# Two-wide streams in the down products, and split passes for the pooled layer's output product

### What does this kernel compute?

```python
# the end of every layer, cut
x = x + (jax.nn.silu(gate) * val) @ w_down                       # layer 1: w_down is 2816 x 1024
def swiglu(h, w_gu, w_down):                                      # layers 2 and 3
    gate, up = jnp.split(h @ w_gu, 2, axis=-1)
    return (jax.nn.silu(gate) * up) @ w_down

def pool_layer(x, mem, ...):
    ...
    grouped = jnp.einsum("bsgc,gcd->bsgd", pooled, w_group).reshape(b, s, POOL_WIDTH) * scale
    mem_out = memory_attention(q_mem, mk, mv)
    x = x + jnp.concatenate([grouped, mem_out], axis=-1) @ w_out  # w_out is 1024 x 1024
    return x + swiglu(rmsnorm(x, norm_ffn), w_gu, w_down)
```

### Which lines change?

The high and the low part of the hidden features come to lie in one tile, `hid`. In a down product the high weights stay loaded for one stream of 512 columns (high part, then low part) that fills the whole bank, and the low weights take 256 columns of the high part into the first half of the bank (`two_wide`). VectorE adds both halves of the bank to x, one after the other. Groups 1 to 3 of `outa` become split products; ScalarE and VectorE make their weights' parts and, in the steps `mh`, those of their input `mixa`. Group 0 stays plain. In the norms that are not in FOLDED (ssm, ffn1, mixb) TensorE sums two products with ones instead of one after a fold. Two small norms of the first layer, with their squares (m5, m6, m7), move to earlier places in the order.

```diff
--- before.py
+++ after.py
@@ -244,6 +244,8 @@
+THREE = [("outa", i) for i in range(1, 4)]
+FOLDED = ("x1", "mem", "mixa", "ffna", "ffnb")
 BRANCHES = ("fox", "mla")
 SOFTMAX = ("fox", "mla", "mema", "memb")
 TICKED = ("xbc", "z", "gate", "brf", "brm")
@@ -292,7 +294,7 @@
     st += [("kt",), ("rope", 0), ("sq", "m3"), ("g", "memkv", 0), ("nm", "m2"), ("kf",), ("rope", 1)]
     st += [("g", "uk", 0), ("nm", "m3"), ("g", "uk", 1), ("sq", "m4"), ("rope", 2)]
     st += [("nm", "m4"), ("sq", "m5"), ("rows",), ("g", "uv", 0), ("g", "uv", 1), ("rope", 3)]
-    st += [("row", "fox", 0), ("row", "fox", 1), ("g", "memkv", 1), ("keep",), ("nm", "m5"), ("sq", "m6")]
+    st += [("nm", "m5"), ("sq", "m6"), ("row", "fox", 0), ("row", "fox", 1), ("g", "memkv", 1), ("keep",)]
     st += [("row", "fox", h) for h in range(2, 6)]
     def starts(heads, t):
@@ -345,6 +347,7 @@
             out += [("L", *h) for h in ends if h[0] in BRANCHES]
             out += [("ev", *g) for g in made]
             out += [("G", *heads[t + 1])] if t + 1 < n else []
+            out += {0: [("nm", "m6"), ("sq", "m7")], 1: [("nm", "m7")]}.get(t, [])
             conv = [g for g in made if g[0] == "xbc"]
             made = [g for g in dense[t] if len(g) == 2 and g[0] in TICKED]
             for g in dense[t]:
@@ -357,7 +360,6 @@
                     if g != made[-1]:
                         out += [("sh", *g), ("sl", *g)]
             out += [("row", "ssd" if t else "fox", h) for h in rows_at.get(t, ())]
-            out += {0: [("nm", "m6"), ("sq", "m7")], 1: [("nm", "m7")]}.get(t, [])
             for i, at in enumerate((26, 28, 30, 33)):
                 if t == at:
                     out += [("hi", "ssm", i), ("sq", "ssm", i)] + ([("ns", "ssm", i)] if i < 3 else [])
@@ -370,8 +372,8 @@
     st += late("mixa", down("1"))
     st += [("g", "qma", 0), ("ns", "mixa", 3), ("nm", "mixa"), ("g", "pool", 2)]
-    pool = [[("g", "pool", 1)], [("g", "pool", 0), ("pl", 0), ("g", "memkv", 2)], [("g", "wg", 2)], [("g", "wg", 1)],
-            [("g", "wg", 0), ("early",)], [("g", "memkv", 3)]]
+    pool = [[("g", "pool", 1)], [("g", "pool", 0), ("pl", 0), ("g", "memkv", 2)], [("g", "wg", 2)], [("g", "wg", 1), ("mh", 2)],
+            [("g", "wg", 0), ("early",), ("mh", 1)], [("mh", 0), ("g", "memkv", 3), ("mh", 3)]]
     st += ticks([("mema", h) for h in range(4)], lambda t: pool[t])
     st += late("ffna", [("g", "outa", n) for n in range(4)]) + [("nm", "ffna"), ("ffn", "a")]
     mixb = late("mixb", down("a"))
@@ -421,7 +423,7 @@
             if key not in load:
                 load[key] = l
                 l += 1
-                if stage in SPLIT or stage[:2] == "up" or stage[:4] == "down":
+                if stage in SPLIT or key in THREE or stage[:2] == "up" or stage[:4] == "down":
                     split[key] = len(split)
             last[key] = g
         g += 1
@@ -614,8 +616,8 @@
         z, zb = zone()
-        hid_hi = zb("hid_hi", [P, NFF, S], F32R)
-        hid_lo = zb("hid_lo", [P, NFF, S], F32R)
+        hid = zb("hid", [P, 2, NFF, S], F32R)
+        hid_hi, hid_lo = hid[:, 0, :, :], hid[:, 1, :, :]
         z.close()
@@ -635,7 +637,9 @@
         mixa = zb("mixa", [P, 8, S])
         padu = zb("padu", [P, 3, 2, 16 + S])
         qma_ = zb("qma_", [P, 2, S])
-        zb("hole5", [P, (2 * NFF - 14) * S - 6 * 16])
+        mixa_h = zb("mixa_h", [P, KC, S], F32R)
+        mixa_l = zb("mixa_l", [P, KC, S], F32R)
+        zb("hole5", [P, (2 * NFF - 30) * S - 6 * 16])
         mem2 = zb("mem2", [P, KC, S])
         z.close()
@@ -937,6 +942,18 @@
                             lhs, rhs = rhs, lhs
                         last = mm(out, lhs, rhs, start=(start and k == 0 and (a, b) == (0, 0)), **kw,
                                   stop=(whole and k == ks[-1] and (a, b) == (1, 0)))
+                return last
+
+            def two_wide(bank, w_of, x2_of, ks, wait=None, whole=True):
+
+
+                main, both = bank[:, 0:S], bank[:, :].rearrange("p (b t) -> p b t", b=2)
+                for k in ks:
+                    if wait is not None:
+                        pe.wait_ge(*wait(k))
+                    mm(both, w_of(0, k), x2_of(k), start=k == 0, stop=False, skip_group_check=True)
+                    last = mm(main, w_of(1, k), x2_of(k)[:, 0, :], start=False, stop=whole and k == ks[-1],
+                              skip_group_check=True)
                 return last
             def staggered(outs, w_of, x_of, first):
@@ -1083,11 +1100,10 @@
                     hidden = lambda k: (up_hid, base + k + 1)
                     for half in range(2):
                         parts = split_parts((stage, 2 * i + half))
-                        last = three(banks[g % RING][:, 0:S],
-                                     lambda a, k: parts[a][:, (k % HALF) * P:(k % HALF + 1) * P],
-                                     lambda a, k: (hid_hi, hid_lo)[a][:, k, :],
-                                     range(half * HALF, (half + 1) * HALF),
-                                     hidden if i == 0 else None, whole=half == 1)
+                        last = two_wide(banks[g % RING],
+                                        lambda a, k: parts[a][:, (k % HALF) * P:(k % HALF + 1) * P],
+                                        lambda k: hid[:, :, k, :], range(half * HALF, (half + 1) * HALF),
+                                        hidden if i == 0 else None, whole=half == 1)
                         if half == 0:
                             last.then_inc(half_done, 1)
                 elif stage == "uq":
@@ -1146,7 +1162,8 @@
                         pe.wait_ge(headed, O_USE["mema", 1] + 1)
                         last = first_out((0, 1, 6, 7))
                     else:
-                        last = feature_major(stage, i, W, KC, 256, two, lambda k: mixa[:, k, :])
+                        pe.wait_ge(mixa_lo, 4)
+                        last = feature3(stage, i, 256, two3, None, (mixa_h, mixa_l))
                 elif stage == "kk":
                     last = feature3(stage, i, 256, two3, after("mixb") if i == 0 else None, (xn2h, xn2l), half)
                 elif stage == "kv":
@@ -1209,7 +1226,13 @@
                         last = mm(b, C("ones"), sqr[:, (2 + c) * S:(3 + c) * S], start=False, stop=(c == 1))
                     last.then_inc(s_done, 1)
                     return
-                pe.wait_ge(folded, n["totals"])
+                if name not in FOLDED:
+                    pe.wait_ge(sq_added, 3 * n["totals"])
+                    product(sums_bank(name)[:, 0:S], [(C("ones"), total[:, c * S:(c + 1) * S]) for c in range(2)])\
+                        .then_inc(s_done, 1)
+                    return
+                n["folded"] += 1
+                pe.wait_ge(folded, n["folded"])
                 mm(sums_bank(name)[:, 0:S], C("ones"), total[:, 0:S], start=True, stop=True).then_inc(s_done, 1)
             def norm_sums(s):
@@ -1775,6 +1798,14 @@
                     splits(GROUP[s[1:]])
                 elif s[0] == "tn":
                     xbc_tanh(s[2])
+                elif s[0] == "mh":
+                    if s[1] == 3:
+                        act.wait_ge(headed, O_USE["mema", 1] + 1)
+                    else:
+                        g = GROUP["wg", s[1]]
+                        act.wait_ge(evacuated[g % RING], g // RING + 1)
+                    A(flat(mixa_h[:, 2 * s[1]:2 * s[1] + 2, :]), flat(mixa[:, 2 * s[1]:2 * s[1] + 2, :]), ACT.Copy)\
+                        .then_inc(mixa_hi, 1)
                 elif s[0] == "rest":
                     act.wait_ge(rest_in, 32)
                     A(expA[:, :], par[:, par_at["A_log"]:par_at["A_log"] + 2 * SSM_H], ACT.Exp, bias=C("zero"))\
@@ -2057,7 +2088,8 @@
                             own(ins)
                 elif stage[:4] == "down":
                     b, free = got(stage, i)
-                    V.tensor_tensor(x[:, i, :], x[:, i, :], b[:, 0:S], ALU.add).then_inc(free, 1)
+                    own(V.tensor_tensor(x[:, i, :], x[:, i, :], b[:, 0:S], ALU.add))
+                    V.tensor_tensor(x[:, i, :], x[:, i, :], b[:, S:2 * S], ALU.add).then_inc(free, 1)
                 elif stage in ("out1", "outa", "outb"):
                     b, free = got(stage, i)
                     stt(pair(x, i), b[:, :], 0.5 if stage == "out1" else 1.0, pair(x, i), ALU.mult, ALU.add)\
@@ -2106,7 +2138,7 @@
                     dve.wait_ge(rstd_ready, n["norms"])
                 V.tensor_tensor(total[:, :], sqr[:, 0:2 * S] if i == 1 else total[:, :],
                                 sqr[:, 0:2 * S] if i == 2 else sqr[:, 2 * S:4 * S], ALU.add).then_inc(sq_added, 1)
-                if i == 3:
+                if i == 3 and name in FOLDED:
                     dve.wait_ge(sq_added, k + 1)
                     V.tensor_tensor(total[:, 0:S], total[:, 0:S], total[:, S:2 * S], ALU.add).then_inc(folded, 1)
@@ -2303,6 +2335,11 @@
                     splits(GROUP[s[1:]])
                 elif s[0] == "fn":
```

(6 more changed lines are left out.)

### What does the profiler show before the change?

One profiled execution on the slowest core, in us unless ns is written; L12 is line 12 of the kernel. 1 busy time (PEld: TensorE's weight loads), 2 busy tenths in 40 slices (PEclk: granted clock), 3 DMA queues, 4 the chain that ended last, 5 costly groups with the idle time before them and its releaser, 6 DMA issues.

```text
span 1111.5 us, 21454 instructions
## 1 busy us (share of the span) xinstructions
PE 1088.2 (98%) x8622; PEld 1039.4 (94%) x8622; DVE 767.8 (69%) x1213; ACT 599.5 (54%) x948; POOL 97.5 (9%) x112
## 2 busy tenths in 40 slices
PE   8999999999999999999999999999999999999997
PEld 8987899999999999999978999999999779999997
DVE  6855898678877999955744677756656446777643
ACT  6675667556646556544423444436657644444353
POOL 0000211055200433200000000000000000000000
PEclk9999999999999999999999999999999999999999
DMA  9445443556545556456524655445643136554451
GB/s 343 151 166 202 155 157 105 177 181 217 169 173 175 178 186 232 148 179 219 176 76 154 243 182 186 162 156 188 227 171 115 39 114 228 190 189 165 157 185 62
DMA packets 33905, 191.07 MB, mean 172 GB/s; under 512 B 3917, under 2 KB 7269, under 8 KB 16677
## 3 DMA queue, kind: packets, MB, share of 16 engines
q1 hardware_dynamic: 33252, 188.95, 48.7%
q10 hardware_dynamic: 576, 1.05, 0.3%
HBM read 187.86 MB, written 2.12 MB: 171 GB/s over the span
## 4 chain that ended last, share of the span: by engine, by line
PE 87%; DVE 7%; ACT 4%; issue 1%; DMA 1%; SPq 0%; DVEq 0%; ACTq 0%
PE bank L938 73%; PE bank L986 5%; DVE w_lo L1865 2%; PE bank L995 1%; PE O L1340 1%; ACT w_hi L1444 1%; PE S L1226 1%; PE bank L1020 1%; PE T L1313 1%; PE bank L1030 1%; ACT pr L1683 1%; DVE padu L1950 1%; DMA x<-x_in 1%; PE O L1345 0%; PE S L1248 0%
## 5 line engine op out<-in xcount | busy, mean ns | idle before, releaser
L1444 ACT ACTIVATE w_hi<-ring 128x1024 fp32r<-128x1024 f32 (+2 forms) x348 | 316.6, 957 | 329.7 <-PE bank L938 329.7
L938 PE MATMUL bank<-xh,w_hi 128*128 128x256 f32 x1600 | 452.9, 283 | 2.4 <-DVE w_lo L1865 1.6
L1865 DVE TENSOR_TENSOR w_lo<-ring,w_hi 128x1024 fp32r<-128x1024 f32 (+2 forms) x348 | 372.9, 1113 | 117.3 <-ACT w_hi L1444 116.4
L938 PE MATMUL bank<-xl,w_hi 128*128 128x256 f32 x1600 | 447.3, 280 | 0.0
L938 PE MATMUL bank<-xh,w_lo 128*128 128x256 f32 x1600 | 445.7, 279 | 0.0
L938 PEld LDWEIGHTS bank<-xh,w_hi 128*128 128x128 f32 x1600 | 300.6, 188 | 6.0 <-issue 4.2
L938 PEld LDWEIGHTS bank<-xl,w_hi 128*128 128x128 f32 x1600 | 300.9, 188 | 0.2
L938 PEld LDWEIGHTS bank<-xh,w_lo 128*128 128x128 f32 x1600 | 300.7, 188 | 0.0
L938 PE MATMUL bank<-hid_hi,w_hi 128*128 128x256 f32 x528 | 148.2, 281 | 0.5 <-DVE w_lo L1865 0.5
L938 PE MATMUL bank<-hid_lo,w_hi 128*128 128x256 f32 x528 | 148.1, 280 | 0.0
L938 PE MATMUL bank<-hid_hi,w_lo 128*128 128x256 f32 x528 | 148.1, 280 | 0.0
(11 more groups left out here) (327 smaller groups left out, 1561.3 us busy)
## 6 DMA issues: line engine op xcount, KB each, us to landing
ring<-w_up SPq DMA_DIRECT2D x22, 1024.0 KB, 4.9
ring<-w_upa SPq DMA_DIRECT2D x22, 1024.0 KB, 4.8
ring<-w_upb SPq DMA_DIRECT2D x22, 1024.0 KB, 4.8
ring<-w_gate SPq DMA_DIRECT2D x12, 1024.0 KB, 4.9
ring<-w_down SPq DMA_DIRECT2D x16, 704.0 KB, 4.0
ring<-w_downa SPq DMA_DIRECT2D x16, 704.0 KB, 4.0
ring<-w_downb SPq DMA_DIRECT2D x16, 704.0 KB, 4.0
ring<-w_xbc SPq DMA_DIRECT2D x6, 1024.0 KB, 4.9
```

The lines of the kernel that those rows point to most:

```text
L938: last = mm(out, lhs, rhs, start=(start and k == 0 and (a, b) == (0, 0)), **kw, stop=(whole and k == ks[-1] and (a, b) == (1, 0)))
L1444: A(w_hi[:, q % 2, a:e], raw[:, a:e], ACT.Copy).then_inc(hi_ready, 1)
L1865: last = V.tensor_tensor(w_lo[:, q % 2, a:e], raw[:, a:e], w_hi[:, q % 2, a:e], ALU.subtract)
```

### How long did it take before?

| | |
|---|---|
| time, median of 3 runs | 1114.51 us |
| time of the profiled execution | 1113.32 us |
| its span | 1111.5 us |
| granted TensorE clock, mean | 0.997 of full speed |
| TensorE matmul busy | 1088.2 us, 98% |
| TensorE weight load busy | 1039.4 us, 94% |
| VectorE busy | 767.8 us, 69% |
| ScalarE busy | 599.5 us, 54% |
| GpSimd busy | 97.5 us, 9% |
| share of TensorE in the chain that ended last | 87% |
| mean HBM rate | 172 GB/s |

### What happened to the run time?

Run time stayed within half a per cent, down by 0.39%.

The changed kernel takes 1110.12 us (median of 6 runs, 1110.05 to 1111.26) against 1114.62 us before (median of 6 runs, 1113.62 to 1115.53). The ratio is 0.9961, 95% interval 0.995 to 0.9973. The forecast was 1105.0 us, between 1101.5 and 1110.5: the direction was right, and the gain was forecast at 9.5 us, twice what came. The measured time lies just inside the range.

The account below looks back on a forecast made before the run. TensorE, busy for 98% of the span, was taken to bound the kernel; 1114.5 - 8 (down products) - 3.9 (output product) + 0.5 + 0.5 (second addition) + 1.3 (products with ones) = 1104.9, predicted as 1105.0 us, between 1101.5 and 1110.5.

Parts of the forecast that it names:

- The down products' gain: Down stages: a chunk falls from 350 to 333 ns, 9 us over 528 chunks; 8 us was taken.
- the plain float32 records: Hint for the down products: starts 215.8 ns apart, one weight load each, supposedly 256 columns passed twice with the load almost hidden.
- The rival that the forecast named: Down products: every weight change costs a fixed 10 ns, so the gain is 5 us; no chance of its own given.
- The output product: Pooled layer's output: 48 plain products of 432 ns become 350 ns each, 3.9 us less.
- Little new waiting: Output product: splitting weights loads ScalarE and VectorE, busy 8.9 and 10.6 of 21.1 us, so little new waiting expected there.
- The second addition: Down groups: an added VectorE addition of 0.42 us each, on the path only behind the last; charged 0.5 plus 0.5 us.
- The tail: Behind the last down group: the second VectorE addition lies on the path there, about 0.5 us.
- The stage ends: Other stage ends, where TensorE has independent chunks to work on: the second addition costs perhaps 0.5 us in all.
- The second product with ones: Three norms: one more plain product with ones on TensorE, 0.43 us each, 1.3 us slower in all.

### Why was the prediction only half right?

**The main cause.** The measured gain of 4.5 us (1114.62 to 1110.12) is made of the split passes in the pooled layer's output product (with them undone the kernel takes 1112.79 us, 2.7 more than the changed kernel's 1110.12) and of three small norms of the first layer (m5, m6, m7) moved to earlier places (1113.39 us with them moved back, 3.3 more), and is cut by the change of the down products, which costs 1.9 us (1108.18 us with it undone). The down products lose because their result now lies in two halves of a bank: VectorE's second addition costs 5.2 us (1104.93 us without it), more than the 3.3 us that the wide stream gives (1104.93 against 1108.18 us, both with one addition). The single effects need not add up: their sum, with 0.9 us for leaving VectorE's fold of the squares out of three norms, is -5.0, and the whole is -4.5. That the measured time lies inside the forecast range at all is luck: with these norms moved back, which the forecast had left out, it is 1113.39 us, outside it.

**The forecast took it that TensorE bounds the down products and the output product, so that only its time per product counts.** Before the change it was busy from end to end there. What failed was the inference from that: the chain behind it (VectorE's addition to x, ScalarE's square and scaled parts of x, then the rounded part w_hi of the next weights and VectorE's remainder w_lo) had almost no room left. With one addition and three products of 256 columns an undisturbed group of a down stage is 7.74 to 7.83 us long. With two additions the fifth and seventh groups of every down stage are 8.02 to 8.07 us long, whether the high weights take one stream of 512 columns or two products of 256. So the chain with one addition, 0.45 us shorter, comes to about 7.6 us. By this estimate the slack was 0.1 to 0.2 us, which no view shows as a wait.

**The down products' gain, forecast at 8 us for the wide stream, is 3.3 us, and this is the largest error.** The failed step took the plain float32 records, 215.8 ns apart with 256 columns and, as supposed, two passes, as the cost of a long stream in float32r. The stream of 512 columns takes 230 ns and not 216, the product of 256 takes 117 to 119. So most of the cost grows with the columns, about 112 ns for 256 more, and only the rest can be saved by dropping a weight load. A chunk costs 346.8 ns and not 333 (an undisturbed group of 22 takes 7.63 us), and it cost 352.0 or 356.0 ns before and not 350 (528 products in 61.95 or 62.66 us). That saves 5 or 9 ns, which over 528 chunks is 2.7 to 4.9 us. The rival that the forecast named, a fixed 10 ns for each weight change and 5 us in all, comes closer. The Trainium skill ("TensorE: Matmul & The Clock Gate", section "Back-to-back issue gap") gives 262 and 518 cycles at full clock for single matmuls of 256 and 512 columns, 109 and 216 ns. At a granted clock of 1.00 the plain float32 records agree with 216 if each passes 256 columns twice; the float32r products do not, they take 117 to 119 and 230 ns, and the measurement decides.

**The output product, forecast at 3.9 us, is 3.5 us in its own stretch and 2.7 us in all.** The price of a split product was nearly right: groups 1 to 3, 48 products, take 16.99 us instead of 20.53, 354 ns each instead of 428, where the forecast had 350 instead of 432. The Trainium skill ("FP8 and Floating Point Precision", section "TensorE Precision Notes") has true float32 as four passes; the trace agrees, since 432 ns for a plain product of 256 columns is four times 108, and 109 is the figure above for one pass of 256 columns. "Little new waiting" was wrong: TensorE waits 1.2 us for w_lo in the next up stage, whose first loads can be split only when the split output groups have used both buffers, and the stretch ahead of group 1 is 0.7 us longer, with a wait of 0.6 us for the input mixa, which the same engines now split as well. The busy shares of ScalarE and VectorE, about half, said nothing of this, since what limits them is the order and the two buffers. Part of the loss was given back by a faster pitch in that up stage (124.95 us without the wait, 125.19 with it), so that the 2.7 us are in part luck: without the pitch they would be about 1.5 (an estimate, 2.7 less 1.2).

**The second addition, forecast at 1.0 us, costs 5.2 us.** The tail was right (0.45 against 0.5 us). The stage ends cost 0.8 us instead of 0.5. The 3.9 us inside the down stages were missed altogether. The addition was called off the path everywhere but at the ends; it lies on the chain that makes the next weights ready.

**The second product with ones, charged at 1.3 us, is a gain.** The charge took the extra product for pure cost. With VectorE's fold of the two halves of the squares back in the three norms, and one product with ones in each, the kernel takes 1111.00 us, 0.9 slower by the medians (1110.63 to 1111.81 us against 1110.05 to 1111.26); about 0.4 of that is seen in the first up stage and 0.3 behind the second down stage. In the first up stage TensorE waits 1.2 us for w_lo with the fold and 0.4 us without it, so the extra product of 0.43 us costs less than the wait that VectorE, free of the fold, shortens.

**The moved norms were left out of the sum** and are the largest gain, 3.3 us: 2.2 us in the first layer, where three TensorE waits of 0.8 to 1.0 us go away and one of 0.7 comes, and 1.1 us more by a faster pitch in the second up stage of the profiled executions.

**What stays open.** The pitch of the 256-column products is one of two values in each up stage, and it makes up to 1.2 us for each up stage in any difference here. What sets it was not found. About 1.2 us of the gain by the output product and 1.1 us of that by the moved norms is this pitch, and whether the edits cause it is not shown. The first down group of the first block takes 9.0 to 9.1 us instead of 8.54 in the changed kernel and in every variant of it; which part of the change does that was not found either.

### What carries over to other kernels?

Before a change adds work to an engine that sits off the path, follow the chain that ends in the next buffer that the bounding engine needs, and compare its length with the time that hides it; a stage with no idle time and half-busy helpers can still have a slack of only 0.1 to 0.2 us, as here. Price a longer stream by how the pitch of that data type grows with columns, not by another type's records. And read every part of a diff, a reordering of two lines too: here it brought 3.3 us, as much as the wide streams do without their second addition.

### What did the hardware show that was not expected?

- Float32r products at a granted clock of 1.00: 256 columns start every 116.7 or 117.8 ns in the up stages and every 117.3 or 118.7 ns in the down stages, 512 columns take 230 ns. A chunk of 512 and 256 costs 346.8 ns, three of 256 cost 352.0 or 356.0 ns. In all profiled executions with 512 and 256 the undisturbed groups take 7.63 us or, in places, up to 7.72.
- The pitch of 256-column products has two levels, 116.67 and 117.79 ns, both at a granted clock of 1.00, and holds one of them through a whole up stage of about 125 us. The kernel before had the slow level in its first and second up stage and the fast one in the third; the changed kernel has it fast, fast and slow. The windows view, for the products that read xh alone (two of three), three stretches of 60 us in the up stages, first the kernel before and then the changed one:

```profile
360.00:420.00 60.00, 60.00 (x342) 1.00 0.55 191
620.00:680.00 60.00, 60.00 (x341) 1.00 0.55 192
940.00:1000.00 60.00, 60.00 (x345) 1.00 0.53 191
```

```profile
360.00:420.00 60.00, 60.00 (x344) 1.00 0.52 180
620.00:680.00 60.00, 60.00 (x344) 1.00 0.53 188
940.00:1000.00 60.00, 60.00 (x341) 1.00 0.53 192
```

- More products in 60 us mean the faster pitch. The instructions of these stages are the same in all the kernels. The runs of the kernel with the fold back in every norm fall into 1110.6 to 1111.1 and 1111.7 to 1111.8 us, and the profiled one, 1111.81 us, has the slow level in its second up stage. That would fit a level that can differ from execution to execution; only one execution of each kernel was profiled, so it is not shown.
